# The down tiles of a streamed feed-forward run two groups behind the up tiles, the last one comes in four pieces, and a raw tile gets one more place

## The chip, the cores and the metric

The kernel runs on the 8 cores of one Trainium2 chip, the same program on each core with its own rows of the input. The metric is the device time of the slowest core in microseconds (us). Engines in the text: PE multiplies matrices, DVE and ACT work element by element, POOL does small side work, SP issues most transfers.

## The reference

One layer of a streaming encoder with 2048 channels. The part that the change touches is the feed-forward at its end:

```
z = rmsnorm(x) @ w_in                       # attention, memory attention, recurrence
x = x + concat(A, M, B) @ w_out             # w_out is 2048 x 2048
up = causal_dwconv3(rmsnorm(x) @ w_up)      # w_up is 2048 x 12288
val, gate = split(up)
x = x + (gelu(gate) * val) @ w_down         # w_down is 6144 x 2048
```

All is in float32. Each core computes 72 rows of the layer's output.

## The kernel before

**Tiles.** All weights come as tiles of 128 x 2048 floats (1 MB each), one transfer per tile, and 204 in all: 44 of the x part (`TILES_X`), 16 of w_out, 96 of w_up and 48 of w_down. A tile is numbered c in the order of its use. Each is used in two halves of precision: ACT casts the raw tile to `w_high` (the function `split` of ACT), DVE writes raw minus high over the raw tile (`w_low`, the function `split` of DVE), and PE multiplies the input's high and low part by `w_high` and its high part by `w_low`, so three products for each 512 columns.

**Places.** In this second half of the kernel (from tile `TILES_X` on) a raw tile sits in one of `RAW_F` = 9 places, taken in turn by `RAW_TURN`, and a high tile in one of 4. Places 0 to 3 are the raw_room of the x part, 4 and 5 lie over mem_k and mem_v, 8 over the gates' weights (`gates_room`), 6 and 7 over x itself and so come free when the last tile of the x part is used. `load(c)` on SP waits until the tile before in the same place is used (`tile_used`, which PE counts up), then issues the transfer. SP issues in the order of c and waits in that order. When c is `TILES_X + 5` is loaded, SP waits for all tiles of the x part and issues x_raw (the rows of x that are added) and par_f (parameters), then goes on:

```
                    if c == TILES_X + RAW_X + 1:

                        sp.wait_ge(tile_used, TILES_X)
                        sp.dma_start(x_raw[:], x_own).then_inc(own_in, 16)
```

**Feed-forward.** `STEPS` of a group g are four val tiles, four gate tiles and four down tiles. There are 12 groups (`GROUPS`) of 512 columns of w_up. In the step of a group the down tiles are those of the group before, so group 0 has none, and a thirteenth round holds only down tiles. `up_tile` makes 72 x 512 values of val or gate in a PSUM bank; ACT copies and scales them (`read_up`), PE turns them (`turn_up`), DVE copies the turned rows (`copy_up`, L1499), ACT and DVE do the convolution (`taps`, `convolve_up`), ACT the gelu, DVE the product ff (`gated_ff`), and ACT and DVE split ff into ff_h and ff_l (`high_ff`, `low_ff`). `gather` multiplies ff by a down tile and sums in four banks, `acc`. For the last group this chain runs in a hurried order (`late(g)` is false, `hurry`), since its down tiles follow at once.

**The end.** The last tile's products are done bank by bank; each `acc_ready` releases an addition on DVE (L1561, 72 x 512), and each addition a store of y on SP. The engines run their instructions in the written order; `AHEAD` = 2 tiles is how far ACT and DVE split ahead of PE.

Of the kernel before, what the change touches and what calls it, by code (L numbers as in the profile page):

```python
# [29 lines left out]
P = 128  # L30
# [6 lines left out]
ROWS = 72  # L37
# [90 lines left out]
for _u in range(U_OUT):  # L128
    PARTS.append((_u, "part"))
    if turn_tiles(_u):  # L130
# [10 lines left out]
FF = [(kind, g - (kind == "down"), n) for g in range(GROUPS + 1) for kind, n in STEPS  # L141
      if (g > 0 if kind == "down" else g < GROUPS)]
FF_AT = {what: TILES_1 + n for n, what in enumerate(FF)}
N_TILES = TILES_1 + len(FF)
AHEAD = 2

# [3 lines left out]
RAW_F, HIGH_F = 9, 4  # L150
RAW_TURN = [RAW_X, RAW_X + 1, RAW_X + 4] + list(range(RAW_X)) + [RAW_X + 2, RAW_X + 3]
# [13 lines left out]
FROM_GATES = TILES_X + 2  # L165
HIGH_BEFORE = [before(HIGH, c) for c in range(N_TILES)]
# [3 lines left out]
def encoder(nc, xT, x_own, memT, w_mem, w_in, w_wide, w_out, w_up, w_down, params, params_f, rg_w, cache_kT,  # L170
            cache_v, cache_mkT, cache_mv, table_a, table_p, table_s, mask_a, mask_m,
            y_out, k_out, v_out, mk_out, mv_out, b_conv_out, b_h_out, f_conv_out):
    with ExitStack() as ctx:
# [80 lines left out]
        sb("gates_room", [P, TILE])  # L254
        rg = over("rg", [P, 2, RT, P], gates_at)
# [22 lines left out]
        for n in range(RAW_F - RAW_X - 3 + HIGH_F - HIGH_X):  # L278
            place.take(f"spare{n}", [P, TILE])
            spare.append(place.last)  # L280
        raw_places = [raw_at + 4 * n * TILE for n in range(RAW_X)] + [mem_k_at, mem_v_at] + spare[:2] + [gates_at]
# [9 lines left out]
        gate_act = place.take("gate_act", [P, TILES_4, OUT])  # L291
        ff_h, ff_l = ([place.take(f"{name}{n}", [P, TILES_4, ROWS], F32R) for n in range(2)] for name in ("ff_h", "ff_l"))
        place = Place(rec_at, 4 * 6 * SLOTS)
        x1_h = place.take("x1_h", [P, KT, ROWS], F32R)
        x1_l = place.take("x1_l", [P, KT, ROWS], F32R)
        up = over("up", [P, 2, TILES_4, ROWS], q_at)
# [18 lines left out]
        tile_in = [sem(f"tile_in{n}") for n in range(RAW_F)]  # L315
        tile_high = sem("tile_high")
# [135 lines left out]
        def late(g):  # L452

            return g < GROUPS - 1

        def ff_tile(g, kind, n):

            return FF_AT.get((kind, g - 1 if kind == "down" else g, n))
# [5 lines left out]
        with nc.Block() as block:  # L464
# [3 lines left out]
            def _(sp):  # L468
# [184 lines left out]
            def _(pe):  # L653
# [175 lines left out]
                def gather(c, high, low, first, last):  # L829

                    pe.wait_ge(tile_high, c + 1)
                    if last:
                        pe.wait_ge(tile_low, c + 1)
                        for n in range(4):
                            w = slice(n * WIDE, (n + 1) * WIDE)
# [3 lines left out]
                        pe.wait_ge(acc_ready, 4 if c < TILES_1 else 8)  # L839
                        pe.sem_inc(tile_used, 1)  # L840
# [75 lines left out]
                for g in range(GROUPS + 1):  # L916
                    for kind, n in STEPS:
                        if kind != "down" and g < GROUPS:
                            up_tile(("val", "gate").index(kind), g, n)
                        elif kind == "down" and g:  # L920
                            if n == 0:
                                pe.wait_ge(ff_low, g)
                            if g == 1 and n == 0:
                                pe.wait_ge(x1_ready, 4)
                            gather(FF_AT["down", g - 1, n], ff_h[(g - 1) % 2][:, n, :], ff_l[(g - 1) % 2][:, n, :], g == 1 and n == 0,
                                   g == GROUPS and n == TILES_4 - 1)
                        if g < GROUPS and (kind, n) == ("gate", 1):
                            turn_up(g, 0)
                        if g < GROUPS and (kind, n) == ("down", 1 if late(g) else 0):
# [4 lines left out]
            def _(act):  # L934
                def split(c):
# [3 lines left out]
                    act.wait_ge(tile_in[RAW[c]], 16 * RAW_USE[c])  # L939
# [242 lines left out]
                def high_ff(g):  # L1182
                    act.wait_ge(ff_ready, g + 1)
                    if g >= 2:
                        act.wait_ge(tile_used, FF_AT["down", g - 2, TILES_4 - 1] + 1)
                    nc.scalar.copy(ff_h[g % 2][:], ff[:]).then_inc(ff_high, 1)
# [4 lines left out]
                for g in range(GROUPS + 1):  # L1191
                    for kind, n in STEPS:
                        c = ff_tile(g, kind, n)
                        hurry = kind == "down" and not late(g)
                        if c and not hurry:
                            split(c + AHEAD)
                        if g and late(g - 1) and (kind, n) == ("val", 0):
                            gelu(g - 1)
                        if g and late(g - 1) and (kind, n) == ("val", 2):
                            high_ff(g - 1)  # L1200
                        if g < GROUPS:
# [6 lines left out]
                            elif (kind, n) == ("down", 3 if late(g) else 1):  # L1208
                                taps(g, 1)
                        if g == GROUPS - 1 and (kind, n) == ("down", 2):  # L1210
                            gelu(g)
                        if g == GROUPS - 1 and (kind, n) == ("down", 3):
                            high_ff(g)
                        if c and hurry:
                            split(c + AHEAD)


            @block.vector
            def _(dve):
# [10 lines left out]
                def split(c):  # L1230

                    if c < N_TILES:
# [294 lines left out]
                def low_ff(g):  # L1527
                    dve.wait_ge(ff_high, g + 1)
                    if g >= 2:
                        dve.wait_ge(tile_used, FF_AT["down", g - 2, TILES_4 - 1] + 1)  # L1530
                    vec.tensor_tensor(ff_l[g % 2][:], ff[:], ff_h[g % 2][:].bitcast(F32), ALU.subtract).then_inc(ff_low, 1)
# [214 lines left out]
```

## Time and profile before

| | |
|---|---|
| median of 3 runs | 909.94 us (909.75 to 971.52) |
| profiled execution | 906.46 us |
| its span on the slowest core (core 6) | 904.3 us |
| spans of all cores | 894.3 to 904.3 us |
| busy share of the span, core 6 | PE 93%, DVE 78%, ACT 64%, POOL 16% |

The profile is of one execution. The span goes from a core's first instruction to its last; the execution's time is 2.2 us longer, since more lies around it. The median is 3.5 us above the profiled execution. Each later row is of core 6 unless its group names another.

### The profile page before, as it was taken

The page shows a single profiled execution, that of the slowest core. Times are in us where ns is not written, and L with a number is a line of the kernel's source. Part 1 is how long each engine was busy: PE and PEld are TensorE (multiplying, and loading weights), DVE is VectorE, ACT ScalarE, POOL GpSimd, SP SyncE. Part 2 cuts the span into 40 slices and gives each one's busy share as a digit, 9 for nine tenths or more (in the row PEclk, how much of TensorE's full clock was granted, in tenths as well). Part 3 has the DMA queues.
Part 4 walks back from the last instruction along what each step waited for, and adds up shares of the span by engine and source line. Part 5 has one row for each costly group of instructions (what it writes and reads, how often), then busy time and mean ns, then how long its engine had stood idle before and what let it go on. Part 6 is the DMA issues. An engine that isn't in the chain of part 4 may idle for free.

```text
span 904.3 us, 10189 instructions; the slowest of 8 cores (894.3 to 904.3 us)
## 1 busy us (share of the span) xinstructions
PE 844.1 (93%) x3878; PEld 565.6 (63%) x3878; DVE 703.1 (78%) x760; ACT 575.4 (64%) x586; POOL 146.8 (16%) x165
## 2 busy tenths in 40 slices
PE   2988999899999999999999999999999999999997
PEld 1986557677877877776555666555555545555554
DVE  5897987777454455549788999889798888888988
ACT  7454785675343233338597787777777777677764
POOL 4654872201111101100001201010000010000001
PEclk9999999999999999999989999999999999999999
DMA  8984997222233225529999999999999999999993
GB/s 272 307 267 143 304 325 184 63 94 90 81 109 111 69 99 181 170 74 327 341 344 338 334 341 342 342 331 342 337 345 330 345 338 342 330 341 346 342 326 106
DMA packets 34796, 229.56 MB, mean 254 GB/s; under 512 B 4836, under 2 KB 5372, under 8 KB 8052
## 3 DMA queue, kind: packets, MB, share of 16 engines
q1 hardware_dynamic: 32364, 223.97, 73.7%
q0 software_dynamic: 2384, 4.94, 2.4%
q8 instruction: 31, 0.51, 0.2%
q14 instruction: 17, 0.14, 0.1%
HBM read 227.37 MB, written 3.00 MB: 255 GB/s over the span
## 4 chain that ended last, share of the span: by engine, by line
PE 45%; DMA 26%; DVE 18%; ACT 6%; issue 5%; SPq 0%; ACTq 0%; DVEq 0%
DMA w_raw<-in_w_down 12%; DMA w_raw<-in_w_up 12%; DVE w_low L1234 8%; PE part L797 8%; PE part L798 8%; PE part L803 7%; ACT w_high L942 3%; PE turned_bank L903 3%; PE turned_bank L898 2%; PE turned_bank L899 2%; DVE conv L1514 2%; PE score_pair L903 2%; PE score_pair L899 2%; PE score_pair L898 2%; PE mean L849 1%
## 5 line engine op out<-in xcount | busy, mean ns | idle before, releaser
L1234 DVE TENSOR_TENSOR w_low<-w_raw,w_high 128x2048 fp32r<-128x2048 f32 x204 | 473.4, 2331 | 78.7 <-ACT w_high L942 77.0
L942 ACT CAST w_high<-w_raw 128x2048 fp32r<-128x2048 f32 x204 | 386.9, 1905 | 133.5 <-DMA w_raw<-in_w_up 53.9
L797 PE MATMUL part<-x_h,w_high 128*128 128x512 f32 x320 | 133.3, 416 | 0.0
L798 PE MATMUL part<-x_l,w_high 128*128 128x512 f32 x320 | 125.8, 393 | 0.0
L644 POOL COPY f_last<-up 128x8 f32<-128x8 f32 x48 | 22.2, 495 | 447.1 <-DVE up L1504 447.1
L803 PE MATMUL part<-x_h,w_low 128*128 128x512 f32 x320 | 80.2, 397 | 0.0
L898 PE MATMUL turned_bank<-w_high,x_h 128*72 128x512 f32 x192 | 76.8, 400 | 0.0
L899 PE MATMUL turned_bank<-w_high,x_l 128*72 128x512 f32 x192 | 76.5, 399 | 0.0
L898 PE MATMUL score_pair<-w_high,x_h 128*72 128x512 f32 x192 | 76.0, 396 | 0.0
L899 PE MATMUL score_pair<-w_high,x_l 128*72 128x512 f32 x192 | 75.7, 394 | 0.0
L797 PEld LDWEIGHTS part<-x_h,w_high 128*128 128x128 f32 x320 | 60.4, 189 | 16.1 <-issue 4.0
L798 PEld LDWEIGHTS part<-x_l,w_high 128*128 128x128 f32 x320 | 60.5, 189 | 15.7 <-issue 3.8
L803 PEld LDWEIGHTS part<-x_h,w_low 128*128 128x128 f32 x320 | 58.4, 188 | 11.2
L903 PE MATMUL turned_bank<-w_low,x_h 128*72 128x512 f32 x192 | 53.8, 402 | 7.2 <-DVE w_low L1234 7.0
L797 PE MATMUL part<-mem_h,w_high 128*128 128x256 f32 x128 | 36.6, 318 | 19.1 <-ACT w_high L942 11.2
L903 PE MATMUL score_pair<-w_low,x_h 128*72 128x512 f32 x192 | 53.0, 397 | 0.9 <-DVE w_low L1234 0.5
L1016 ACT ACTIVATE prob<-prob,row 72x640 f32<-72x640 f32 (+1 forms) x12 | 9.5, 796 | 60.4 <-DVE row L1323 60.3
L614 POOL TENSOR_TENSOR x_l<-x,x_h 128x440 fp32r<-128x440 f32 x16 | 42.8, 2686 | 22.4 <-ACT x_h L964 22.4
L1514 DVE SCALAR_TENSOR_TENSOR conv<-up,par_f,conv 128x70 f32<-128x70 f32 x192 | 43.0, 288 | 2.4 <-ACT conv L1174 1.6
L903 PEld LDWEIGHTS turned_bank<-w_low,x_h 128*72 128x72 f32 x192 | 26.3, 143 | 28.9 <-DVE w_low L1234 14.5
L1174 ACT ACTIVATE conv<-up,par_f 128x70 f32<-128x70 f32 x96 | 34.9, 435 | 9.6 <-DVE up L1504 9.6
L797 PEld LDWEIGHTS part<-mem_h,w_high 128*128 128x128 f32 x128 | 27.4, 214 | 20.7 <-issue 15.8
(244 smaller groups left out, 1253.4 us busy)
## 6 DMA issues: line engine op xcount, KB each, us to landing
w_raw<-in_w_up SPq DMA_DIRECT2D x96, 1024.0 KB, 22.1
w_raw<-in_w_down SPq DMA_DIRECT2D x48, 1024.0 KB, 21.8
w_raw<-in_w_in SPq DMA_DIRECT2D x20, 1024.0 KB, 5.1
w_raw<-in_w_wide SPq DMA_DIRECT2D x16, 1024.0 KB, 6.8
w_raw<-in_w_out SPq DMA_DIRECT2D x16, 1024.0 KB, 13.9
w_raw<-in_w_mem SPq DMA_DIRECT2D x8, 1024.0 KB, 8.5
x<-in_xT SPq DMA_DIRECT2D x4, 1024.0 KB, 16.1
mem<-in_memT SPq DMA_DIRECT2D x4, 512.0 KB, 11.0
```

Source lines behind the costliest of these rows:

```text
L614: nc.gpsimd.tensor_tensor(x_l[:, k, 0:OWN_AT], x[:, k, 0:OWN_AT], x_h[:, k, 0:OWN_AT].bitcast(F32), ALU.subtract).then_inc(x_low, 1)
L644: ins = nc.gpsimd.tensor_copy(f_last[:, TILES_4 * g:TILES_4 * (g + 1), n, s * HALO:(s + 1) * HALO], up[:, n, :, at:at + HALO])
L797: mm(out, w_h[:, w], high[:, k, :], start=k == 0, stop=False)
L798: mm(out, w_h[:, w], low[:, k, :], start=False, stop=False)
L803: ins = mm(out, w_l[:, k * P:(k + 1) * P], high[:, k, :], start=False, stop=k == KT - 1)
L898: mm(out, x1_h[:, k, :], high_of(c)[:, w], start=k == 0, stop=False)
L899: mm(out, x1_l[:, k, :], high_of(c)[:, w], start=False, stop=False)
L903: ins = mm(out, x1_h[:, k, :], low_of(c)[:, w], start=False, stop=k == KT - 1)
L942: nc.scalar.copy(high_of(c)[:], raw_of(c)[:]).then_inc(tile_high, 1)
L1174: ins = nc.scalar.activation(conv[:, which, i, :], up[:, which, i, 0:OUT], ACT.Identity, bias=col_f("conv_f_b", t), scale=col_f("conv_f_w" ...
L1234: vec.tensor_tensor(low_of(c)[:], raw_of(c)[:], high_of(c)[:].bitcast(F32), ALU.subtract).then_inc(tile_low, 1)
L1514: ins = vec.scalar_tensor_tensor(conv[:, which, i, :], up[:, which, i, k:k + OUT], col_f("conv_f_w", k * 2 * FT + t), conv[:, which, i, :] ...
```

## The change

The down tiles of a group now stand two groups behind its up tiles (`BEHIND` = 2), so the rounds of groups 0 and 1 have none and two rounds of only down tiles end the program. ff_h and ff_l get three buffers each in place of two, and gate_act moves to another place. The hurried order of the last group is gone. The last tile (`LAST`) is loaded, cast, subtracted and multiplied in four pieces of 512 columns, each with its own semaphore, and DVE adds a finished bank between the subtractions. There is a tenth raw place, `further_room`, of its own memory; the fourth tile of w_out takes it without a wait (`FROM_START`).

```diff
+BEHIND = 2
+FF = [(kind, g - BEHIND * (kind == "down"), n) for g in range(GROUPS + BEHIND) for kind, n in STEPS
+      if (g >= BEHIND if kind == "down" else g < GROUPS)]
...
-RAW_F, HIGH_F = 9, 4
-RAW_TURN = [RAW_X, RAW_X + 1, RAW_X + 4] + list(range(RAW_X)) + [RAW_X + 2, RAW_X + 3]
+RAW_F, HIGH_F = 10, 4
+RAW_TURN = [RAW_X, RAW_X + 1, RAW_X + 4, RAW_X + 5] + list(range(RAW_X)) + [RAW_X + 2, RAW_X + 3]
...
@@ load, on SP
-                    elif RAW_BEFORE[c] is not None:
+                    elif c != FROM_START and RAW_BEFORE[c] is not None:
                         sp.wait_ge(tile_used, RAW_BEFORE[c] + 1)
+                    if c == LAST:
+                        for n in range(4):
+                            some = slice(n * WIDE, (n + 1) * WIDE)
+                            sp.dma_start(raw_of(c)[:, some], source(c)[:, some]).then_inc(last_in[n], 16)
+                        return
...
@@ gather, on PE
                         for n in range(4):
+                            if c == LAST:
+                                pe.wait_ge(last_high, n + 1)
+                                pe.wait_ge(last_low, n + 1)
...
@@ split, on ACT
+                    if c == LAST:
+                        for n in range(4):
+                            some = slice(n * WIDE, (n + 1) * WIDE)
+                            act.wait_ge(last_in[n], 16)
+                            nc.scalar.copy(high_of(c)[:, some], raw_of(c)[:, some]).then_inc(last_high, 1)
+                        return
...
@@ split and finish, on DVE
+                    if c == LAST:
+                        for n in range(4):
+                            some = slice(n * WIDE, (n + 1) * WIDE)
+                            dve.wait_ge(last_high, n + 1)
+                            vec.tensor_tensor(low_of(c)[:, some], raw_of(c)[:, some], high_of(c)[:, some].bitcast(F32),
+                                              ALU.subtract).then_inc(last_low, 1)
+                            if n:
+                                finish(n - 1)
...
+                def finish(n):
+
+                    dve.wait_ge(acc_ready, 4 + n + 1)
+                    some = slice(n * WIDE, (n + 1) * WIDE)
+                    vec.tensor_tensor(x1[:, some], acc[n][0:ROWS, :], x1[:, some], ALU.add).then_inc(y_ready, 1)
```

SP's order at the seam between the x part and w_out, before (the number behind w_raw names a place: 71, 72 and 75 are places 4, 5 and 8, and 67 to 70 are 0 to 3):

```order
L491 DMA w_raw_71<-in_w_out 128x2048 [waits mem_stored,turn_ready]
L491 DMA w_raw_72<-in_w_out 128x2048 [waits mem_stored,turn_ready]
L491 DMA w_raw_75<-in_w_out 128x2048 [waits mean_ready]
L491 DMA w_raw_67<-in_w_out 128x2048 [waits tile_used]
L491 DMA w_raw_68<-in_w_out 128x2048 [waits tile_used]
L491 DMA w_raw_69<-in_w_out 128x2048 [waits tile_used]
L519 DMA x_raw<-in_x_own 72x2048 [waits tile_used]
L520 DMA par_f<-in_params_f 128x576
L491 DMA w_raw_70<-in_w_out 128x2048 [waits tile_used]
```

And now, where 76 is the new place:

```order
L501 DMA w_raw_71<-in_w_out 128x2048 [waits mem_stored,turn_ready]
L501 DMA w_raw_72<-in_w_out 128x2048 [waits mem_stored,turn_ready]
L501 DMA w_raw_75<-in_w_out 128x2048 [waits mean_ready]
L501 DMA w_raw_76<-in_w_out 128x2048
L501 DMA w_raw_67<-in_w_out 128x2048 [waits tile_used]
L501 DMA w_raw_68<-in_w_out 128x2048 [waits tile_used]
L529 DMA x_raw<-in_x_own 72x2048 [waits tile_used]
L530 DMA par_f<-in_params_f 128x576
L501 DMA w_raw_69<-in_w_out 128x2048 [waits tile_used]
L501 DMA w_raw_70<-in_w_out 128x2048 [waits tile_used]
```

The fourth w_out tile has lost its wait, and six w_out tiles stand ahead of x_raw in both.

DVE's order at the program's end, before, from the last group's second convolution on:

```order
L1514 SCALAR_TENSOR_TENSOR conv<-up,par_f,conv 128x70 x8
L1234 TENSOR_TENSOR w_low_84<-w_raw_75,w_high_88 128x2048
L1525 TENSOR_TENSOR ff<-conv,gate_act 128x4x70
L1531 TENSOR_TENSOR ff_l_98<-ff,ff_h_96 128x288
L1234 TENSOR_TENSOR w_low_76<-w_raw_67,w_high_85 128x2048
L1234 TENSOR_TENSOR w_low_77<-w_raw_68,w_high_86 128x2048
L1234 TENSOR_TENSOR w_low_78<-w_raw_69,w_high_87 128x2048
L1234 TENSOR_TENSOR w_low_79<-w_raw_70,w_high_88 128x2048
L1561 TENSOR_TENSOR x_90<-mean,x_90 72x512 x2
L1561 TENSOR_TENSOR x_90<-part,x_90 72x512 x2
```

And now, from the product ff of the last group on:

```order
L1556 TENSOR_TENSOR ff<-conv,gate_act 128x4x70 [waits conv_done,gate_gelu]
L1562 TENSOR_TENSOR ff_l_101<-ff,ff_h_98 128x288 [waits tile_used,ff_high]
L1259 TENSOR_TENSOR w_low_77<-w_raw_67,w_high_89 128x2048 [waits tile_high]
L1259 TENSOR_TENSOR w_low_78<-w_raw_68,w_high_90 128x2048 [waits tile_high]
L1259 TENSOR_TENSOR w_low_79<-w_raw_69,w_high_87 128x2048 [waits tile_high]
L1259 TENSOR_TENSOR w_low_80<-w_raw_70,w_high_88 128x2048 [waits tile_high]
L1259 TENSOR_TENSOR w_low_83<-w_raw_73,w_high_89 128x2048 [waits tile_high]
L1253 TENSOR_TENSOR w_low_84<-w_raw_74,w_high_90 128x512 [waits last_high] x2
L1266 TENSOR_TENSOR x_92<-mean,x_92 72x512 [waits acc_ready]
L1253 TENSOR_TENSOR w_low_84<-w_raw_74,w_high_90 128x512 [waits last_high]
L1266 TENSOR_TENSOR x_92<-mean,x_92 72x512 [waits acc_ready]
L1253 TENSOR_TENSOR w_low_84<-w_raw_74,w_high_90 128x512 [waits last_high]
```

Between ff_l and the additions stood four whole tiles and now stand five whole ones and the four pieces, with the additions between the pieces.

## Rows read from the trace of the kernel before

**Rows 1.** The page: the span, and the DMA share in 40 slices

```profile
span 904.3 us, 10189 instructions; the slowest of 8 cores (894.3 to 904.3 us)
DMA  8984997222233225529999999999999999999993
```

**Rows 2.** Stages of core 6: busy time by engine, PE clock, DMA share, GB/s

```profile
404.00:430.00 26.00, 25.86 (x125) 16.38 (x124) 24.58 (x17) 21.77 (x17) 0.54 (x1) 1.00 0.97 311
450.00:560.00 110.00, 106.34 (x472) 64.89 (x471) 99.13 (x124) 87.02 (x97) 10.12 (x12) 0.97 1.00 340
700.00:870.00 170.00, 160.37 (x692) 91.80 (x691) 147.16 (x155) 124.09 (x110) 4.98 (x18) 1.00 1.00 339
```

**Rows 3.** Groups by line and form, DVE and ACT: busy, mean ns, idle before

```profile
L1234 DVE TENSOR_TENSOR w_low<-w_raw,w_high 128x2048 fp32r<-128x2048 f32 x204 | 473.4, 2331 | 78.7 <-ACT w_high L942 77.0
...
L1369 DVE TENSOR_TENSOR rec<-rec 128x512 f32<-128x512 f32 x4 | 2.7, 686 | 0.2 <-ACT rec L1057 0.2
...
L978 ACT ACTIVATE z_work<-z 128x512 f32<-128x512 f32 x8 | 5.0, 624 | 0.0
```

**Rows 4.** Order of time on SP, 366 to 450 us: start, length, what

```profile
366.02 26.14 SPq L491 DMA_DIRECT2D w_raw<-in_w_out  x3
403.64 0.32 SPq L519 DMA_DIRECT2D x_raw<-in_x_own  x1
...
404.41 21.04 SPq L491 DMA_DIRECT2D w_raw<-in_w_out  x10
```

**Rows 5.** Tile w_raw, the last two issues one by one

```profile
L491 SPq DMA_DIRECT2D w_raw<-in_w_down x1: 328/328/328, 867.7 to 867.7; - x1
DMA to landing us min/median/max: 21.9/21.9/21.9
...
L491 SPq DMA_DIRECT2D w_raw<-in_w_down x1: 328/328/328, 871.0 to 871.0; - x1
DMA to landing us min/median/max: 21.0/21.0/21.0
```

**Rows 6.** Order of time from 886 us on: start, length, engine, what

```profile
888.37 5.59 ACT L942 CAST w_high<-w_raw 128x2048 fp32r<-128x2048 f32 x3
888.50 0.46 DVE L1531 TENSOR_TENSOR ff_l<-ff,ff_h 128x288 fp32r<-128x288 f32 x1 [0.50 <-ACT ff_h L1186]
888.87 8.89 DVE L1234 TENSOR_TENSOR w_low<-w_raw,w_high 128x2048 fp32r<-128x2048 f32 x4
...
897.91 0.42 PE L836 MATMUL mean<-w_high,ff_h 128*72 128x512 f32 x1
...
898.83 1.39 DVE L1561 TENSOR_TENSOR x<-mean,x 72x512 f32<-72x512 f32 x2 [1.07 <-PE mean L838]
...
899.55 2.38 SPq L526 DMA_DIRECT2D out_y<-x  x4
...
900.22 1.38 DVE L1561 TENSOR_TENSOR x<-part,x 72x512 f32<-72x512 f32 x2
```

**Rows 7.** Tile w_raw, issues from 450 to 470 us

```profile
DMA to landing us min/median/max: 12.0/12.1/18.7
```

**Rows 8.** Order of time on DVE: val's copy of groups 0, 1 and 2

```profile
477.93 0.46 DVE L1499 COPY up<-score_pair 128x288 f32<-128x288 f32 x1
...
504.12 0.45 DVE L1499 COPY up<-score_pair 128x288 f32<-128x288 f32 x1
...
537.57 0.45 DVE L1499 COPY up<-score_pair 128x288 f32<-128x288 f32 x1
```

**Rows 9.** Core 7: its tile issued at 864.4, its stage 884 to 888, its end

```profile
L491 SPq DMA_DIRECT2D w_raw<-in_w_down x1: 327/327/327, 864.4 to 864.4; - x1
...
DMA to landing us min/median/max: 23.8/23.8/23.8
884.00:888.00 4.00, 3.19 (x12) 1.54 (x12) 3.50 (x4) 2.89 (x3) 0.00 (x0) 1.00 0.94 363
897.16 1.39 DVE L1561 TENSOR_TENSOR x<-part,x 72x512 f32<-72x512 f32 x2
```

More of the change, by code:

```diff
@@ L165 @@
 FROM_GATES = TILES_X + 2
+FROM_START = TILES_X + 3
 HIGH_BEFORE = [before(HIGH, c) for c in range(N_TILES)]
@@ L254, in encoder @@
         sb("gates_room", [P, TILE])
+        further_at = here()
+        sb("further_room", [P, TILE])
         rg = over("rg", [P, 2, RT, P], gates_at)
@@ L290, in encoder @@
         conv = place.take("conv", [P, 2, TILES_4, OUT])
-        gate_act = place.take("gate_act", [P, TILES_4, OUT])
-        ff_h, ff_l = ([place.take(f"{name}{n}", [P, TILES_4, ROWS], F32R) for n in range(2)] for name in ("ff_h", "ff_l"))
+        ff_h, ff_l = ([place.take(f"{name}{n}", [P, TILES_4, ROWS], F32R) for n in range(BEHIND + 1)]
+                      for name in ("ff_h", "ff_l"))
         place = Place(rec_at, 4 * 6 * SLOTS)
@@ L295, in encoder @@
         x1_l = place.take("x1_l", [P, KT, ROWS], F32R)
+        gate_act = place.take("gate_act", [P, TILES_4, OUT])
         up = over("up", [P, 2, TILES_4, ROWS], q_at)
@@ L315, in encoder @@
         tile_in = [sem(f"tile_in{n}") for n in range(RAW_F)]
+        last_in = [sem(f"last_in{n}") for n in range(4)]
+        last_high = sem("last_high")
+        last_low = sem("last_low")
         tile_high = sem("tile_high")
@@ L914, in turn_up @@
                     ins.then_inc(up_turned, 1)
-                for g in range(GROUPS + 1):
+                for g in range(GROUPS + BEHIND):
                     for kind, n in STEPS:
@@ L1207, in _ @@
                                 read_up(g, 1)
-                            elif (kind, n) == ("down", 3 if late(g) else 1):
+                            elif (kind, n) == ("down", 3):
                                 taps(g, 1)
[L1210 to L1215, printed above, removed]
             @block.vector
@@ L1528, in low_ff @@
                     dve.wait_ge(ff_high, g + 1)
[L1529 to L1533 removed]
+                    if g >= 3:
+                        dve.wait_ge(tile_used, FF_AT["down", g - 3, TILES_4 - 1] + 1)
+                    vec.tensor_tensor(ff_l[g % 3][:], ff[:], ff_h[g % 3][:].bitcast(F32), ALU.subtract).then_inc(ff_low, 1)
+                for g in range(GROUPS + BEHIND):
                     for kind, n in STEPS:
                         c = ff_tile(g, kind, n)
[L1536 to L1537 removed]
+                        if c:
                             split(c + AHEAD)
[L1539 removed]
+                        if 0 < g <= GROUPS and (kind, n) == ("val", 1):
                             gated_ff(g - 1)
[L1541 removed]
+                        if 0 < g <= GROUPS and (kind, n) == ("val", 3):
                             low_ff(g - 1)
@@ L1547, in _ @@
                                 convolve_up(g, 0)
-                            if (kind, n) == ("down", 2 if late(g) else 0):
+                            elif (kind, n) == ("down", 2):
                                 copy_up(g, 1)
-                            elif (kind, n) == ("down", 3 if late(g) else 1):
+                            elif (kind, n) == ("down", 3):
                                 convolve_up(g, 1)
-                        if g == GROUPS - 1 and (kind, n) == ("down", 2):
-                            gated_ff(g)
-                            low_ff(g)
-                        if c and hurry:
-                            split(c + AHEAD)
-                for n in range(4):
-                    dve.wait_ge(acc_ready, 4 + n + 1)
-                    some = slice(n * WIDE, (n + 1) * WIDE)
-                    vec.tensor_tensor(x1[:, some], acc[n][0:ROWS, :], x1[:, some], ALU.add).then_inc(y_ready, 1)
+                finish(3)
 _INS = ["xT", "x_own", "memT", "w_mem", "w_in", "w_wide", "w_out", "w_up", "w_down", "params", "params_f", "rg_w", "cache_kT", "cache_v",
```

60 lines of the change are left out of this document (28 added, 32 removed).

## Prediction

> **What bounds the kernel now.** I read the page's 40 slices first, then the stages, then the tail of the slowest core, backwards from its last instruction. The slices [rows 1] show the transfers near their limit from about 407 us on, where w_out, w_up and w_down are streamed. The table of stages [rows 2] gives that a number: 340 GB/s from 450 to 560 us and 339 GB/s from 700 to 870 us, both with a DMA share of 1.00, while DVE is busy for 147 of 170 us and ACT for 124. One tile is 1,048,576 bytes, so one tile costs 1.0486 MB / 339 GB/s = 3.09 us of stream. DVE, the busiest engine per tile beside PE, needs 2.3 us for one [rows 3]. This half of the kernel is therefore set by bytes, and only two things can shorten it: tiles moved ahead of the stream's start, or a shorter tail behind the last landing.
>
> The start of the stream is in SP's rows [rows 4]. Three w_out tiles are issued one by one between 366.0 and 392.2 us (each waits for a used place), then nothing until x_raw at 403.6 us, and from there issue after issue. Ahead of x_raw SP has issued six of the w_out tiles: three places that come free early, and three of the raw_room.
>
> The tail is in two groups [rows 5, 6]. The last tile but one is issued at 867.7 and lands 21.9 us later, at 889.6; the last is issued at 871.0 and lands at 892.0 [rows 5]. At that moment DVE is behind: it has made ff_l of the last group at 888.5, and then splits four tiles in a row, 888.87 to 897.76; PE begins the last tile's products at 897.9, and four additions on DVE end at 901.6 [rows 6]. The span ends at 904.3, so 2.7 us are the store of y. From the last landing to the last addition are 9.6 us. Of these only what exceeds the bare work on the last tile can be won.
>
> **The extra raw place.** It removes the wait of the fourth w_out tile, and each later tile waits for a tile one further back. SP's order shows what that is worth at the seam: the fourth tile goes out right behind the third, the next two take the waits that the fourth and fifth had, and then comes x_raw, whose place in the code hangs on the tile's number and not on the place. It still waits for all tiles of the x part. So six tiles are ahead of the wait at 403.6 us before and after; they only arrive earlier, in a stretch in which the queue has gaps anyway. Of the stream itself no byte is moved ahead. **Gain at the seam: 0 us.** Were one more tile moved ahead, it would be 3.1 us; that is the end of the range for this term.
>
> Inside the stream one more place means one more tile in flight. The rows from issue to landing say how thin the cover gets: the minimum between 450 and 470 us is 12.0 us, after the products of w_out, where PE and DVE work on x1 [rows 7]; later it is 21 to 23 us. The rate is 340 at the thin and 339 GB/s at the thick end [rows 2], so a deeper queue carries nothing more. **0 us**, but the cover becomes 12.0 + 3.1 = 15.1 us.
>
> **Down tiles two groups behind.** Work is not added: 48 down tiles, 96 up tiles, the same products. What moves is the place of the down tiles: groups 0 and 1 now both run without any, and the last eight tiles are all down tiles. The copies of the turned rows show what a group costs without and with them [rows 8]: 26.2 us from group 0's to group 1's (eight tiles, 24.7 us of stream), and 33.5 us from group 1's to group 2's (its twelve tiles, 37.1 us of stream). Today group 0 loses 1.5 us on the stream and group 1 wins back 3.6. After the change group 1 loses 1.5 as well, so at its end the cover is 5 us thinner than today, less the 3.1 us of the extra place: 15.1 us, less 1.5 in each of the two groups, is 12.1 us. The stream does not run dry. **0 us in the middle.**
>
> At the end the move takes the chain conv, gelu, ff, ff_h, ff_l off the tail: it now lies eight tiles (24.7 us) ahead of the last. DVE, ACT and PE then only wait for tiles. What is late next is the last tile but one, which lands just ahead of the last, whole.
>
> **The last tile in four pieces.** ACT casts it in four, DVE subtracts in four, with the additions to x1 between them. From the nearest rows [rows 3]: a cast of 128x512 takes 0.62 us, a subtraction of 128x512 0.69 us, and a whole tile 2.3 us on DVE and 1.9 us on ACT (5.59 us for three); an addition 0.69 us and PE's three products of a piece 0.92 us until DVE can start (897.91 to 898.83) [rows 6].
>
> The sum on core 6, with today's landings:
> - last tile but one lands at 889.6; cast to 891.5, subtraction to 893.8.
> - DVE then has four subtractions and four additions, 8 x 0.69 = 5.5 us.
> - It waits twice: the first addition needs PE to finish the previous tile's low products (four, some 0.9 us, to 894.7) and the first piece (0.92), so 895.65 against DVE free at 895.2: 0.45 us. The last addition needs 0.92 us behind the last subtraction, of which 0.69 are filled: 0.25 us.
> - end of the additions: 893.8 + 5.5 + 0.7 = 900.0 us, against 901.6 today. Span 900.0 + 2.7 = 902.7 us, a gain of 1.6 us.
>
> The cores differ. On core 7 the last tile but one lands at 864.4 + 23.8 = 888.2 us, so by the same sum its additions end at 898.6; today they end at 898.55, a gain of nothing [rows 9]. So the slowest core stays core 6, and its gain is the metric's. The bounds of this term: if DVE were free when the last piece lands at 892.0, the bare chain is 0.62 + 0.69 + 0.92 + 0.69 = 2.9 us, an end at 894.9 and a gain of 6.7 us; if no interleaving helps, nothing. I take 1.6 because DVE's work is fixed by the landing of the tile before, which the change does not cut. The pieces stand in the queue behind that tile and cannot pass it.
>
> The core's stream itself is shared. Core 7 moves 363 GB/s between 884 and 888 us [rows 9], above the stream's 339, when other cores have ended. So a core that ended later would be helped a little, and the landings should not shift. The Trainium skill (HBM Reference, Specifications) says that the two cores of a domain share about 716 GB/s, some 358 each with both streaming, more alone; the 339 here sit below that share, so the rule and these rows both leave no room for a deeper queue.
>
> **Sum.** Profiled execution 906.46 us, less 1.6, is 904.9 us. The median of the runs is 909.94, 3.5 us above the profiled one. Predicted: 909.94 - 1.6 = **908.3 us**.
>
> **The rivals.**
> - *A tile is moved ahead after all*, or the deeper queue lets the landings end one tile earlier: 3.1 us more, 905.2 us. For it: today's gap between 392.2 and 403.6. Against it: SP's order. Chance 0.12.
> - *The tail is short*: pieces land well apart from the tile before them, and DVE is free at each. Up to 6.7 us, about 904 us. For it: the landings' distance varies from core to core, 2.4 us on core 6 and more elsewhere would let DVE come free in time. Against it: it takes over 5 us of distance, where the stream gives 3.1. Chance 0.12.
> - *The pieces do not overlap, slower*. Four transfers of 256 KB each pay their own latency. The last store of y (72x512, 144 KB) needs 904.3 - 901.9 = 2.4 us from its issue to the end [rows 6]; four in series would be 9.6 us in place of 3.1, the last landing comes 6.5 us later. If all of it adds to the sum above, core 6 ends at 902.7 + 6.5 = 909.2 us, 4.9 above today's 904.3: 914.8 us. (If the bare rest of 2.9 us follows the last piece, it is 892.0 + 6.5 + 2.9 + 2.7 = 904.1, today's time; I price the dearer end.) It decides from the point at which a piece's own time exceeds a quarter of a tile's stream, 0.77 us. Against it: tiles in the queue land 3 us apart with 21 us each in flight, so latencies overlap. Chance 0.07. The Trainium skill (DMA: Bandwidth & Descriptors, Rules for kernel authors) wants at least 1 MiB in a DMA for most of the peak, which speaks for this rival; the overlap of the landings [rows 5] speaks against it here.
> - *The stream runs dry in groups 0 and 1*: each us beyond the cover of 12.0 us is one lost. Lost 3 us: 911.3 us. Against it: the count above. Chance 0.05.
> - The forecast, 907 to 909.5 us: 0.61. The rest, 0.03, has no name.
>
> **How the numbers follow.** The range of 903.5 to 911.5 us leaves out the serial pieces, the extreme of the short tail and the unnamed rest. 2% is 18.2 us, about what a measurement of this kernel can tell from no change, and no case reaches that far: within 2% 0.94, faster 0.03, slower 0.03.
>
> **What would show it.** SP's rows: six tiles ahead of x_raw, the gap before it still there, now longer. The stages: 339 GB/s as before. Issue to landing: around 25 us late in the stream, and no share below 1.00 between 480 and 560. Tail: ff_l some 25 us ahead of the last landing, the last whole tile split 4.2 us behind its landing, and 8 us from the last landing to the last addition. I am wrong if the last landing moves by over 2 us on the slowest core, if DVE waits for the pieces, or if DMA has gaps behind group 0.

## The result

| | before | changed |
|---|---|---|
| median of 9 runs each, us | 909.75 | 912.26 |
| lowest and highest, us | 906.93 to 971.52 | 909.82 to 915.55 |
| span of the slowest core, us | 904.3 (core 6) | 910.4 (core 7) |

The ratio is 1.0033, 95% interval [1.0018, 1.0049]: the changed kernel is slower by about 3 us, and its time lies above the range of 903.5 to 911.5 us. A second comparison gave 1.0029 [1.0014, 1.0043] (k1_after_again, below). Some executions of any kernel are several per cent longer, with the cores of one die at a lower granted clock (970.29 us at 0.82 to 0.83 on cores 4 to 7, among those of the kernel before beside e1); medians are of all executions, ratios of those without this.

The page of the changed kernel, its span and DMA share as in [rows 1], and the clock in the same slices:

```profile
span 910.4 us, 10198 instructions; the slowest of 8 cores (902.2 to 910.4 us)
...
PEclk9999999999999999999989999999999999999998
DMA  8884997122233225619999999999999999999992
```

Two slices have a digit 8 in the clock. The seam is where [rows 4] had it: on SP, six w_out tiles are issued between 353.4 and 378.8 us, and then SP waits for x_raw's place until 404.6. Columns: start, length, what.

```profile
353.44 25.70 SPq L501 DMA_DIRECT2D w_raw<-in_w_out  x6
404.63 0.32 SPq L529 DMA_DIRECT2D x_raw<-in_x_own  x1
```

The stages of its core 7, as in [rows 2] (busy time of PE, of PEld, which loads PE's weights, of DVE, ACT and POOL, then the clock, DMA share and GB/s), and four slices of the tail:

```profile
404.00:430.00 26.00, 25.90 (x124) 16.34 (x123) 23.54 (x17) 21.09 (x15) 0.54 (x1) 1.00 0.91 290
450.00:560.00 110.00, 103.50 (x452) 62.66 (x451) 99.05 (x125) 87.87 (x100) 10.13 (x12) 0.95 1.00 337
700.00:870.00 170.00, 160.25 (x691) 91.48 (x688) 144.73 (x147) 124.07 (x110) 15.55 (x18) 1.00 1.00 337
880.00:884.00 4.00, 2.96 (x13) 1.55 (x11) 3.34 (x10) 1.00 (x4) 1.98 (x3) 1.00 1.00 338
884.00:888.00 4.00, 1.80 (x5) 1.05 (x6) 2.28 (x2) 4.00 (x4) 0.00 (x0) 0.62 1.00 355
888.00:892.00 4.00, 4.00 (x11) 2.25 (x10) 4.00 (x3) 3.75 (x3) 0.00 (x0) 0.53 0.87 334
892.00:896.00 4.00, 4.00 (x19) 2.46 (x18) 4.00 (x3) 3.17 (x4) 0.00 (x0) 1.00 0.10 38
```

The stream has a share of 1.00 through the middle: it does not run dry. The thin end of the cover, 12.0 us in [rows 7], is 15.2 us now, and the copies of groups 0 to 3, as in [rows 8], come at 479.93, 506.12, 531.15 and 564.55 us: two groups of 26.2 and 25.0 us without down tiles, then 33.4. All this went as forecast. The new thing is in the tail, and here the forecast's signs fail: ff_l of the last group was to come some 25 us ahead of the last landing and comes at 884.38, 9.9 us ahead, and 8 us were to lie between the last landing and the last addition. Between 880 and 884 us ACT works for 1.00 of 4 us; then PE works for 1.80 of 4, and its granted clock falls to its lower level (1.2 of 2.4 GHz), with a mean of 0.53 from 888 to 892. The order of time there shows who holds whom (columns: start, length, engine, line, what, and in brackets the idle time before it and its releaser):

```profile
878.90 2.29 DVE L1259 TENSOR_TENSOR w_low<-w_raw,w_high 128x2048 fp32r<-128x2048 f32 x1
...
881.10 1.82 DVE L1545 SCALAR_TENSOR_TENSOR conv<-up,par_f,conv 128x70 f32<-128x70 f32 x8
...
882.96 0.44 ACT L1204 ACTIVATE gate_act<-conv 128x280 f32<-128x280 f32 x1 [2.48 <-DVE conv L1545]
883.43 0.45 DVE L1556 TENSOR_TENSOR ff<-conv,gate_act 128x280 f32<-128x280 f32 x1 [0.50 <-ACT gate_act L1204]
883.91 0.43 ACT L1210 CAST ff_h<-ff 128x288 fp32r<-128x288 f32 x1 [0.52 <-DVE ff L1556]
884.25 7.29 ACT L966 CAST w_high<-w_raw 128x2048 fp32r<-128x2048 f32 x4
884.38 0.46 DVE L1562 TENSOR_TENSOR ff_l<-ff,ff_h 128x288 fp32r<-128x288 f32 x1 [0.50 <-ACT ff_h L1210]
886.17 11.10 DVE L1259 TENSOR_TENSOR w_low<-w_raw,w_high 128x2048 fp32r<-128x2048 f32 x5 [1.34 <-ACT w_high L966]
...
886.20 1.13 PE L865 MATMUL mean<-w_high,ff_h 128*72 128x512 f32 x2 [3.24 <-ACT w_high L966]
...
887.98 1.05 PE L865 MATMUL mean<-w_high,ff_l 128*72 128x512 f32 x2
...
892.51 0.63 PE L865 MATMUL mean<-w_high,ff_l 128*72 128x512 f32 x2
```

Read it from ACT: it waits 2.48 us for group 11's convolution, makes gelu, waits for ff, makes ff_h, and only then, at 884.25, casts a tile that had landed at 880.2. A landed tile lies 4 us uncast, and four then stand in a row. PE waits 3.24 us for that cast. Then two products take 1.05 us where they take 0.63 after 892, so the first tile's twelve products last from 886.20 to 891.39, 5.2 us; the tiles behind it start 2.77 us apart (897.10, 899.87, 902.67). The stream's pitch is 3.1 us, so PE wins back 0.3 us a tile, and only five tiles follow. In the kernel before, the same chain stood behind a cast and between subtractions, with PE's longest wait 1.6 us.

The end, as in [rows 6]:

```profile
902.67 0.40 PE L851 MATMUL mean<-w_high,ff_h 128*72 128x512 f32 x1
...
903.58 0.69 DVE L1266 TENSOR_TENSOR x<-mean,x 72x512 f32<-72x512 f32 x1 [5.10 <-PE mean L853]
...
904.29 3.86 SPq L536 DMA_DIRECT2D out_y<-x  x4
...
905.01 0.43 PE L851 MATMUL part<-w_high,ff_h 128*72 128x512 f32 x1 [0.76 <-DVE w_low L1253]
...
907.14 0.69 DVE L1266 TENSOR_TENSOR x<-part,x 72x512 f32<-72x512 f32 x1 [0.47 <-PE part L853]
```

The last pieces were issued at 871.3 and landed 23.0 us later, at 894.3; the tile ahead of them at 891.7 ([rows 5] has the same for before). PE starts the last tile 8.4 us behind its landing. DVE, which the forecast had as the engine that is late, stands idle for 5.10 us with two subtractions unmade, because the first addition stands ahead of them in its order. From the last landing to the last addition are 13.5 us, where before had 9.6 and the forecast said 8.

### The profile page after: what moved, and what is told of

It reads as the page before. It is cut to its first block, busy times and chain, and to the rows that moved or that the text cites. A ratio compares the mean times of both kernels' runs of the same rounds, so it can differ in the third digit from the quotient of the medians.

```text
span 910.4 us, 10198 instructions; the slowest of 8 cores (902.2 to 910.4 us)
## 1 busy us (share of the span) xinstructions
PE 847.4 (93%) x3878; PEld 569.4 (63%) x3878; DVE 702.3 (77%) x763; ACT 576.2 (63%) x589; POOL 163.9 (18%) x165
## 4 chain that ended last, share of the span: by engine, by line
PE 43%; DMA 24%; DVE 18%; ACT 9%; issue 5%; SPq 0%; ACTq 0%; DVEq 0%
DMA w_raw<-in_w_down 20%; DVE w_low L1259 9%; PE part L807 8%; PE part L808 8%; PE part L813 7%; ACT w_high L966 5%; DMA w_raw<-in_w_up 2%; PE mean L865 2%; PE part L865 2%; PE mean L869 1%; PE turned_bank L915 1%; PE turned_bank L914 1%; DVE conv L1545 1%; PE turned_bank L919 1%; PE part L869 1%
## 5 line engine op out<-in xcount | busy, mean ns | idle before, releaser
L654 POOL COPY f_last<-up 128x8 f32<-128x8 f32 x48 | 38.8, 840 | 427.0 <-DVE up L1535 427.0
L813 PEld LDWEIGHTS part<-x_h,w_low 128*128 128x128 f32 x320 | 58.4, 188 | 11.2
## 6 DMA issues: line engine op xcount, KB each, us to landing
w_raw<-in_w_out SPq DMA_DIRECT2D x16, 1024.0 KB, 16.6
```

The lines of the kernel that those rows point to most:

```text
L654: ins = nc.gpsimd.tensor_copy(f_last[:, TILES_4 * g:TILES_4 * (g + 1), n, s * HALO:(s + 1) * HALO], up[:, n, :, at:at + HALO])
L813: ins = mm(out, w_l[:, k * P:(k + 1) * P], high[:, k, :], start=False, stop=k == KT - 1)
```

## The experiments

For each run I give two numbers beside the ratio, both means over the eight cores of its profile and worked out from each core's landings: the **last landing** of a weight tile, and the **tail** from there to the core's last instruction. At a granted clock of 0.99 the tail hardly depends on how the stream went in that execution, the last landing does. There is one profile for each line; two of the kernel before have tails of 11.5 and 11.2 us, two of the changed kernel 14.4 and 14.5, while the cores of one profile differ by 1 to 3 us. So I read nothing into a difference below 0.5 us.

| kernel | last landing | tail | ratio to before, 95% interval |
|---|---|---|---|
| before | 887.7 | 11.5 | |
| changed | 892.4 | 14.4 | 1.0033 [1.0018, 1.0049] |
| e1_spread | 890.5 | 17.3 | 1.0064 [1.0051, 1.0077] |
| e2_nine_places | 892.4 | 14.9 | 1.0043 [1.0028, 1.0059] |
| e3_place_alone | 891.1 | 11.9 | 1.0008 [0.9991, 1.0026] |
| e4_whole_last | 891.9 | 13.4 | 1.0023 [1.0006, 1.0039] |
| g1_early_chain | 886.3 | 10.1 | 0.9988 [0.9977, 0.9999] |
| g2_adds_behind | 884.7 | 13.5 | 1.0004 [0.9987, 1.0022] |
| g3_all_three | 884.5 | 9.0 | 0.9945 [0.9928, 0.9962] |
| g4_seam | 881.7 | 11.4 | 0.9955 [0.9939, 0.9972] |
| k1_after_again | 887.2 | 14.5 | 1.0029 [1.0014, 1.0043] |
| k2_before_again | 888.6 | 11.2 | |
| k3_pieces_alone | 886.7 | 12.3 | 1.0011 [0.9998, 1.0024] |

The kernel before took 908.9 us beside e1 to e4, 902.55 beside g1 to g4 and 905.4 beside k1 to k3, so kernels of different groups are compared by their ratios.

**e1_spread.** The changed kernel with group 11's chain taken apart, one link behind each of the four tiles of the first round behind group 11 (two rounds of only down tiles follow it):

```diff
-                        if 0 < g <= GROUPS and (kind, n) == ("val", 0):
+                        if 0 < g <= GROUPS and (kind, n) == ("val" if g < GROUPS else "down", 0):
                             gelu(g - 1)
-                        if 0 < g <= GROUPS and (kind, n) == ("val", 2):
+                        if 0 < g <= GROUPS and (kind, n) == ("val" if g < GROUPS else "down", 2):
                             high_ff(g - 1)
```

and ff and ff_l likewise at down 1 and 3.

> The changed kernel with one edit: in the round behind group 11 gelu, ff, ff_h and ff_l stand behind the four down splits, one each, instead of all four ahead of them. Theory A (the last group's chain, run back to back, holds the casts back, PE waits 3.2 us and falls to the lower clock, and cannot catch up): no PE wait above 1 us behind 870 us, granted clock 1.00 there, 8 us from the last landing to the last addition in place of 13.5, and 907.5 to 909 us. Theory B (the loss is all in a slower stream): the tail is as before this edit, 912 us.

It was 914.95 us, slower than the changed kernel. The casts are no longer held, but ff_l now comes at 892.5, and the products of the last group's first tile need it. Its wait list from 860 us on (columns: in total, times, longest us) and its slices:

```profile
DVE x L1266 <- PE mean L853: 8.5, 1, 8.5
...
PE mean L865 <- DVE ff_l L1562: 4.6, 1, 4.6
...
888.00:892.00 4.00, 0.46 (x2) 0.00 (x0) 3.50 (x2) 3.01 (x2) 0.00 (x0) 0.96 0.58 226
892.00:896.00 4.00, 2.97 (x7) 1.74 (x8) 4.00 (x5) 2.87 (x5) 0.00 (x0) 0.50 0.03 10
896.00:900.00 4.00, 4.00 (x14) 2.29 (x13) 0.38 (x1) 0.00 (x0) 0.00 (x0) 0.68 0.00 0
```

So the edit missed its aim, yet it shows the same mechanism at another size: PE waits 4.6 us, the clock falls to the lower level, and the tail grows by 2.9 us.

**e2_nine_places.** The changed kernel without the further place:

```diff
-RAW_F, HIGH_F = 10, 4
-RAW_TURN = [RAW_X, RAW_X + 1, RAW_X + 4, RAW_X + 5] + list(range(RAW_X)) + [RAW_X + 2, RAW_X + 3]
+RAW_F, HIGH_F = 9, 4
+RAW_TURN = [RAW_X, RAW_X + 1, RAW_X + 4] + list(range(RAW_X)) + [RAW_X + 2, RAW_X + 3]
```

> The changed kernel with nine raw places again. Theory B1 (one more tile in flight lowers the stream from 339 to 337 GB/s on all cores): 339 GB/s is back, the last landing is 3 us earlier on the mean of the cores, 909 to 910 us. Theory B2 (the order of down and up tiles lowers it) or B3 (it differs from run to run): 337 GB/s or no pattern, 912 us. Theory A alone: the tail of 13.5 us stays, 912 us.

914.04 us as the median of twelve, of which three took over 950 us; the other nine have a median of 912.0 us. The further place is not what costs: the ratio without it, 1.0043, is no lower than the changed kernel's 1.0033.

This profile also tells the wait from the clock. All eight cores have PE's wait for the cast, 3.2 to 3.8 us long. On six of them the clock falls behind it, and their tails are 14.6 to 16.6 us, 15.4 on the mean. On cores 4 and 6 (waits of 3.6 and 3.2 us) it stays at the upper level, and their tails are 13.5 and 13.6 us. In e4, below, one core of the eight keeps the clock (core 1, wait 3.4 us): its tail is 12.0 us, where the other seven have 13.6 on the mean. So the clock behind the wait makes some 1.6 to 1.8 us of the tail, and the wait alone little (12.0 us on e4's core against 11.5 for the kernel before, both with a whole last tile). These are three cores, so the sizes are rough.

**e3_place_alone.** The kernel before with the tenth place alone (the opposite of that diff, with the place and the missing wait of the fourth tile).

> The kernel before with the tenth raw place alone. Theory B1: 337 GB/s on all cores and 912 to 913 us. Theories A, B2 and B3: nothing changes, 909.8 us, since six w_out tiles are still ahead of x_raw.

909.25 against 908.91 us, with a tail of 11.9 us: no difference that these runs show. The place is worth nothing by itself.

**e4_whole_last.** The changed kernel with the last tile whole, `LAST = -1`, and the four additions in a row.

> The changed kernel with the last tile whole, as before, and the four additions behind it. Theory A: PE is behind by more than the last tile needs, so the pieces are worth under 1 us: 912 to 913.3 us. If the pieces are what costs (their 2 KB rows, four issues, four waits): 910 to 911 us.

911.08 us, the tail 1.0 us shorter than the changed kernel's, and PE's wait for the cast (3.7 us) is still there. So by the tails the pieces are a small part of the loss and the move has most of it; the two timed ratios, 1.0023 and 1.0033, can't be told apart.

**e5 to e8.** The next four kernels ran with a granted clock of 0.87 to 0.90 on the cores of their profiles, and the kernel before took 935.45 us beside them. There the tails were 24 to 27 us in all four, so no reading rests on them, and I ran three of them again as g1, g2 and g4, on the same chip 14 minutes later, when the clock was 0.99. e7 was the kernel before for its profile alone. Their expectations, which hold for the runs again:

> The changed kernel; behind group 11 gelu and ff stand behind the first down split of the next round, ff_h and ff_l behind the second. Theory A (every us that PE waits in the last 30 us costs it the clock and is not made up): no wait of PE above 1.3 us behind 870 us, none of the lower clock there, 11.5 us or less from the last landing to the end of the span on the mean of the cores (14.4 in the changed kernel), 909 us. Rival (the run before with the chain spread out was slow for another reason than its late ff_l): 912 us or more.

> The changed kernel with the four additions behind the four subtractions of the last tile instead of between them. Theory A with PE behind: DVE no longer stands 5 us in front of the first addition with two subtractions unmade, PE does the last tile without a wait, 1.2 us less: 911 us. If the additions' place is without effect: 912.3 us.

> The kernel before with the tenth place, and x_raw issued behind the seventh w_out tile instead of the sixth. If the stream is bound by bytes from 404 us on, one tile less is to come then: the last landing 3.1 us earlier than with the place alone, 906 us. If something else sets the landings: 909.3 us, as with the place alone.

They gave 937.01 (ratio 1.0026 [1.0005, 1.0047]), 937.33 and 934.71 us (0.9991 [0.9972, 1.0011]), e7 934.9. Here e5 is slower than the kernel before, where g1, the same program, is not; why, stays open.

**g1_early_chain.** The chain two links at a time, behind the first and the second split of that round:

```diff
-                        if 0 < g <= GROUPS and (kind, n) == ("val", 0):
+                        if 0 < g < GROUPS and (kind, n) == ("val", 0) or g == GROUPS and (kind, n) == ("down", 0):
                             gelu(g - 1)
-                        if 0 < g <= GROUPS and (kind, n) == ("val", 2):
+                        if 0 < g < GROUPS and (kind, n) == ("val", 2) or g == GROUPS and (kind, n) == ("down", 1):
                             high_ff(g - 1)
```

and on DVE gated_ff behind down 0, low_ff behind down 1.

> The changed kernel; behind group 11 gelu and ff stand behind the first down split of the next round, ff_h and ff_l behind the second; once more, since the run before was on a chip whose granted clock was 0.87 to 0.90 throughout. Theory A: no wait of PE above 1.3 us behind 870 us and none of the lower clock there, 11.5 us or less from the last landing to the end of the span on the mean of the cores (14.4 in the changed kernel), 909 us where the kernel before is at 909. Rival: 912 us or more.

901.81 against 902.55 us, ratio 0.9988 [0.9977, 0.9999]: the loss is gone, and the tail is 10.1 us, 4.3 shorter than the changed kernel's. ACT now casts ahead of gelu and DVE subtracts ahead of ff, in the place where the changed kernel had the four links in a row:

```profile
874.42 1.89 ACT L966 CAST w_high<-w_raw 128x2048 fp32r<-128x2048 f32 x1
875.13 1.82 DVE L1545 SCALAR_TENSOR_TENSOR conv<-up,par_f,conv 128x70 f32<-128x70 f32 x8
...
876.87 2.29 DVE L1259 TENSOR_TENSOR w_low<-w_raw,w_high 128x2048 fp32r<-128x2048 f32 x1
876.99 0.44 ACT L1204 ACTIVATE gate_act<-conv 128x280 f32<-128x280 f32 x1 [0.68 <-DVE conv L1545]
877.34 1.89 ACT L966 CAST w_high<-w_raw 128x2048 fp32r<-128x2048 f32 x1
879.08 0.44 DVE L1556 TENSOR_TENSOR ff<-conv,gate_act 128x280 f32<-128x280 f32 x1
```

PE's waits in that stretch are short (the longest 0.8 us), and its clock stays at the upper level (waits from 860 us on: in total, times, longest; then slices as above):

```profile
PE mean L869 <- DVE w_low L1259: 1.7, 5, 0.6
PE part L851 <- DVE w_low L1253: 1.1, 2, 0.8
...
876.00:880.00 4.00, 3.64 (x17) 1.98 (x16) 3.96 (x8) 2.98 (x4) 0.32 (x1) 1.00 1.03 332
880.00:884.00 4.00, 4.00 (x19) 2.49 (x18) 4.00 (x3) 2.60 (x2) 0.00 (x0) 1.00 0.99 309
884.00:888.00 4.00, 4.00 (x19) 2.31 (x18) 2.58 (x2) 2.58 (x2) 0.00 (x0) 1.00 0.84 266
```

**g2_adds_behind.** The changed kernel with the four additions behind the four subtractions; the chain stays where the change put it.

```diff
-                            if n:
-                                finish(n - 1)
...
-                finish(3)
+                for n in range(4):
+                    finish(n)
```

> The changed kernel with the four additions behind the four subtractions, once more. Theory A: PE still comes late by its wait and the lower clock, but does the last tile without a further wait: 13.2 us from the last landing to the end, 911 us. If the additions' place is without effect: 14.4 and 912.3 us.

903.62 us, ratio 1.0004, tail 13.5. PE's wait of 3.2 us for the cast is still there, but the last tile's subtractions no longer wait for additions that PE has not released. That is worth 0.9 us of tail, as e4 had it.

**g4_seam.** The kernel before with the tenth place, and x_raw behind the seventh w_out tile:

```diff
-                    if c == TILES_X + RAW_X + 1:
+                    if c == TILES_X + RAW_X + 2:
```

> The kernel before with the tenth place and x_raw behind the seventh w_out tile, once more. Stream bound by bytes from 404 us on: 3.1 us less than the place alone (909.3), 906 us. If not: 909 us.

898.95 against 902.55 us, ratio 0.9955. Seven tiles are ahead of x_raw, where the changed kernel had six:

```profile
354.17 39.71 SPq L494 DMA_DIRECT2D w_raw<-in_w_out  x7
405.35 0.32 SPq L522 DMA_DIRECT2D x_raw<-in_x_own  x1
```

The tail is that of before, 11.4 us; what came is an earlier last landing, 881.7 us. The timed gain, 0.45% or 4.1 us with an interval of 2.5 to 5.5, holds the 3.1 us of one tile.

**g3_all_three.** The changed kernel with the edits of g1, g2 and g4 together.

> Both edits together, and x_raw issued behind the seventh w_out tile. Theory A with a stream bound by bytes: 10.5 us from the last landing to the end, 3.1 us less of stream, so 905 us. If the seam gives nothing: 908 us. If PE is late for another reason: 910 us or more.

898.08 us, ratio 0.9945, tail 9.0: the best of all, 0.55% (5.0 us) below the kernel before. Against g4 it is 0.9 us, within their intervals, so the seam carries nearly all of it, though the tail is 2.4 us shorter in the profile. Its last landing, 884.5, is 2.8 us later than g4's and no earlier than that of g2, which lacks the seam's edit (884.7); so what shows the seam's worth is the ratio of g4 against that of e3 (0.9955 and 1.0008, intervals apart), and not the landings of single profiles.

**h1 to h3, k1 to k3.** Open were two things: the changed kernel's last landing is 4.7 us later in its profile than before's, more than its median, and the pieces had not been tried on the kernel before. h1, h2 and h3 ran with a granted clock of 0.91 to 0.94 (920.34, 917.16, 919.60 against 918.53 us; tails of 18 to 20 us), so of them only the landings are told: 887.4 (changed), 886.7 (before), 886.7 (pieces). The same three kernels again, k1, k2 and k3, ran at 0.99. k3 is the kernel before with this in it, and its casts and subtractions by piece:

```diff
+LAST = N_TILES - 1
...
+                    if c == LAST:
+                        for n in range(4):
+                            some = slice(n * WIDE, (n + 1) * WIDE)
+                            sp.dma_start(raw_of(c)[:, some], source(c)[:, some]).then_inc(last_in[n], 16)
+                        return
```

> The changed kernel once more, for its profile on the same chip as the next two. If the 4.7 us later last landing (887.7 before, 892.4 after, means of the eight cores) belongs to the change, this profile shows 4 to 5 us between it and the kernel before; if it belonged to that one execution, it shows under 2 us, and the whole difference lies behind the last landing. Either way TensorE's wait for the cast of a w_down tile is there, over 1.5 us long on some cores, and the last landing is followed by 13 to 15 us. Time: 2 to 3.5 us above the kernel before.

> The changed kernel again. 2 to 3.5 us above the kernel before; 13 to 15 us from the last landing to the span's end, TensorE's wait for a w_down tile's cast over 1.5 us. The last landing itself within 2 us of the kernel before in the next run, as on the last chip (0.7 us), if its 4.7 us belonged to one execution.

> The kernel before with its last w_down tile in four pieces alone, again. As for the run before of this kernel: by the prediction's sum for the pieces up to 1.6 us earlier, by what the pieces cost the changed kernel up to 1 us later; I expect a ratio of 0.998 to 1.001. In the profile, 10.5 to 12.5 us from the last landing to the span's end (11.5 in the kernel before).

The changed kernel again: 908.65 against 905.37 us, last landing 887.2, where k2 (before again) has 888.6. The changed kernel's landing is 1.4 us earlier here and 0.7 us later in h1 and h2, so the 4.7 us were that execution's, not the change's. What stays is the tail, 14.5 against 11.2 us, with the same two lines:

```profile
878.44 0.44 ACT L1204 ACTIVATE gate_act<-conv 128x280 f32<-128x280 f32 x1 [2.74 <-DVE conv L1545]
...
PE mean L865 <- ACT w_high L966: 3.6, 1, 3.6
...
880.00:884.00 4.00, 2.32 (x6) 1.38 (x7) 2.66 (x3) 4.00 (x3) 0.00 (x0) 0.69 0.97 337
884.00:888.00 4.00, 4.00 (x17) 2.42 (x16) 4.00 (x2) 3.87 (x3) 0.00 (x0) 0.89 0.89 317
```

k3_pieces_alone (profile of core 4) took 906.10 us, ratio 1.0011 [0.9998, 1.0024], tail 12.3: the pieces alone cost 1.1 us of tail; the timed interval holds both that and nothing. The first addition waits 1.9 us for PE with two subtractions queued behind it:

```profile
896.46 0.69 DVE L1271 TENSOR_TENSOR x<-mean,x 72x512 f32<-72x512 f32 x1 [1.86 <-PE mean L852]
897.07 0.68 DVE L1258 TENSOR_TENSOR w_low<-w_raw,w_high 128x512 fp32r<-128x512 f32 x1
```

## Why the prediction was wrong

The forecast was 908.3 us, from 909.94 less 1.6; in the paired runs the change costs 2.5 to 3.3 us (the differences of the medians) where 1.6 were to be won.

- **The seam, 0 us: held.** Six tiles stayed ahead of x_raw, e3 shows the place alone at 1.0008 [0.9991, 1.0026], and g4 shows that the tile moved ahead after all, which was a rival, needs x_raw's line moved too.
- **The middle, 0 us: held.** Share 1.00, cover 15.2 us at the thin end (15.1 forecast). That a rate lies below a shared limit is by itself no sign that no room is left; what shows it is this share, at 336 to 341 GB/s from 700 to 870 us in the profiles with a clock of 0.99, with nine places or ten.
- **"At the end the move takes the chain conv, gelu, ff, ff_h, ff_l off the tail ... DVE, ACT and PE then only wait for tiles": this step failed.** The chain did move ahead, but it was priced at nothing there, on the ground that it lies eight tiles, 24.7 us, ahead of the last. It lay less far: ACT and DVE split two tiles ahead of PE, so behind ff_l stand five whole splits and the pieces, as DVE's order had it, and ff_l came 9.9 us ahead of the last landing. In the round behind group 11 there are no val tiles, and the splits between which gelu, ff, ff_h and ff_l stand in every other round hang on those tiles. So the four links stand back to back ahead of the next split; ACT lets a landed tile lie 4 us, PE waits 3.2 to 3.8 us on every core, in this profile its clock falls on all eight, and on the slowest core it needs 5.2 us for the next tile. A lag of over 5 us can't be made up at 0.3 us a tile over five tiles. g1 takes only this away and the tail falls from 14.4 to 10.1 us. That is 2.2 us below the pieces alone (k3), so the move itself did win tail, once the links stood behind work that was due. The kernel's order by engine showed the four links in a row; I read it for what had left the tail, not for who stood behind it.
- **The pieces, 1.6 us won: the size was off.** The sum took DVE as the late engine, gave it 0.7 us of waits, and gave PE none. It was sized for a PE that has caught up, and there its end is near: in g1's core 7 the last addition ends at 897.07, 7.8 us behind its last landing, against 8. But the additions between the subtractions hold PE, which waits for two subtractions, 1.1 us in all: in the changed kernel, in k3, and in g1 as well, where PE has caught up. Behind the subtractions they are cheaper in both cases: by 0.9 us of tail with PE behind (g2), and g3, where PE has caught up, has 9.0 us against g1's 10.1 (it has the seam's edit too). Against a whole last tile the pieces cost 1.0 us (changed against e4) and 1.1 us (k3 against k2). So this part of the 1.6 us was not there to be won in the order in which the change has it.
- **Signs.** The last landing of the slowest core is 2.3 us later (892.0 on core 6, 894.3 on core 7), which the prediction called a sign of being wrong. As k1 and k2 show, it was not the change's.

The account of the tails, from k1 and k2: 14.5 - 11.2 = 3.3 us, of which 1.1 are the pieces (k3) and the rest, 2.2, the move (a difference, not a run: the move alone was not tried). The timed ratio of 1.0029 is 2.6 us. No rival of mine had this mechanism; the one on the other side, pieces in series, did not happen, as all four landed within a tile's time of each other.

Left open: why g3's last landing is 2.8 us later than g4's, which takes up the 2.4 us between their tails, and why last landings of one kernel differ by up to 5 us from execution to execution (892.4 and 887.2 for the changed kernel).

## What to carry to other kernels

When a stage is moved out of a round, look at what stays in that round on each in-order engine: work that was spread between the steps of the moved loop closes up into a chain, and everything behind it waits. A chain "with time enough" must still be put behind work that is already due (g1: 4.3 us of tail for four changed conditions). Price a wait of TensorE with the clock behind it, which can fall or stay from core to core and so sets the slowest one, and with how little it can win back when its pitch (2.77 us) is only just under the stream's (3.1 us). Put additions that wait for TensorE behind the subtractions that it needs (g2, 0.9 us of tail). To move bytes ahead, another buffer is not enough: the instruction that blocks the queue must be moved as well (e3: nothing; g4: 0.45%).

## What the runs showed of the hardware

I had not expected the price of a short wait of TensorE. On the changed kernel's slowest core, core 7, the granted clock was at the lower level for some 5 us of work after 3.24 us without any, and two 128x512 products took 1.05 us in place of 0.63, so one wait of 3.2 us cost 3.2 + 2.4 = 5.6 us of PE's time.

The same wait does not always cost the same. In that profile the clock was at the lower level for about 7 us on cores 0 and 7 and for half of that on the other six; the waits were 3.2 to 3.8 us on all eight. Three cores with such waits kept the upper level: 4 and 6 in e2 (3.6 and 3.2 us) and 1 in e4 (3.4 us). And a shorter one can be followed by the lower level: the longest waits of 1.5 us on core 2 of the kernel before (its clock 0.50 from 872 to 874 us) and on core 7 of k2 (0.50 from 876 to 878 us) were, while with waits of 1.6 and 1.7 us the slowest cores of the same two profiles stayed at the upper level. So the length of one wait does not settle it. In three of the five profiles with this wait for the cast, the slowest core is one on which the clock stayed low for about 7 us (core 7 here, core 3 in e2, core 0 in e4); in g2 and k1 it is not.

And the time of one kernel differs between sessions: the kernel before took 902.55, 905.37, 908.91, 918.53 and 935.45 us beside the groups g, k, e1 to e4, h and e5 to e8, the last two with the granted clock at 0.91 to 0.94 and 0.87 to 0.90. The first and the last of these are of the same chip, 14 minutes apart, so it is not the chip alone.
